# The feature tiles of a first FFN cut into chunks of 4, 4, 3, 3, 4, 4 in place of 4, 2, 4, 4, 4, 4

## The diff under test

The 22 tiles are divided otherwise: the second chunk has four tiles in place of two, and the third and fourth have three in place of four. The first, plain chunk and the last two stay as they are, and so do the number of chunks (six) and of output columns (48). A chunk of three seven-product tiles takes 15 bank uses; one place is then skipped, so that each output column still has two neighbouring banks from an even one on. The skipped place repeats the entry eight before it, so that whoever comes to that bank next waits for its last real use. `early` gives three columns to a chunk of three (before: to the chunk of two), two to the others. `down_part` now waits for both banks of a column where their last uses are of different kinds.

```diff
-CHUNKS = (4, 2, 4, 4, 4, 4)
+CHUNKS = (4, 4, 3, 3, 4, 4)
...
             BANK_USES += [(_what, _i - PLAIN) for _what in ("P6", "P1", "P7", "P5", "P4")]
+    if len(BANK_USES) % 2:
+
+        BANK_USES.append(BANK_USES[-8])
     B_DOWN.append(len(BANK_USES))
...
             def early(n):
-                return 3 if n == 2 else 2
+                return 3 if n == 3 else 2
 
             def down_part(c, j, first_f, end_f):
                 n, b, g = CHUNKS[c], B_DOWN[c] + 2 * j, G_DOWN[c] + j
                 if first_f == 0:
                     wait_bank(b)
+                    if BANK_USES[b - 8] != BANK_USES[b - 7]:
+                        wait_bank(b + 1)
                     pe.wait_ge(granule_split, g + 1)
```

## What the kernel has to compute

```python
D_MODEL, D_FF, SEQ = 1024, 2816, 1024          # 2816 = 22 feature tiles of 128

def swiglu_ffn(h, w_gate, w_up, w_down):
    return (jax.nn.silu(h @ w_gate) * (h @ w_up)) @ w_down

x = x + 0.5 * swiglu_ffn(rmsnorm(x, ffn1_norm), ffn1_w_gate, ffn1_w_up, ffn1_w_down)   # touched
h = rmsnorm(x, mix_norm)
proj = h @ w_in               # conv branch, q, k, v of three dilated head groups, two gates
...
x = x + (sigmoid(g_conv) * y_conv + sigmoid(g_attn) * y_attn) @ w_o
x = x + 0.5 * swiglu_ffn(rmsnorm(x, ffn2_norm), ffn2_w_gate, ffn2_w_up, ffn2_w_down)
return rmsnorm(x, final_norm)
```

## The kernel as it stood

| what | value |
|---|---|
| time, median of 3 runs | 868.43 us (867.12 to 868.46) |
| profiled execution, its own time | 868.03 us |
| its span, slowest core (core 3) | 866.3 us |
| PE busy | 839.1 us, 97% |
| PE weight load busy (overlaps PE) | 788.6 us, 91% |
| DVE busy | 669.6 us, 77% |
| ACT busy | 398.9 us, 46% |
| granted TensorE clock, all cores | 0.997 to 0.999 |

### Profiler output for the unedited kernel

How to read it: one execution, slowest core, us unless ns; L and a number is a source line. 1 busy time by engine, 2 the same in 40 slices (tenths; PEclk the granted TensorE clock), 3 DMA queues, 4 the chain that set the end, 5 groups by cost and what they waited for, 6 DMA issues and landing times.

```text
span 866.3 us, 12354 instructions; the slowest of 8 cores (863.3 to 866.3 us)
## 1 busy us (share of the span) xinstructions
PE 839.1 (97%) x4924; PEld 788.6 (91%) x4924; DVE 669.6 (77%) x959; ACT 398.9 (46%) x490; POOL 54.2 (6%) x43
## 2 busy tenths in 40 slices
PE   3999999999999999999999999999999999899997
PEld 2999999999999999999999989988997787888886
DVE  2889977886567757775776966967999986989986
ACT  4534423343133313341442344464233678698875
POOL 2400000000000000000000431100000003100000
PEclk9999999999999999999999999999999999999999
DMA  8220213123112411141114125557243476899993
GB/s 241 100 98 1 98 53 142 51 97 128 61 29 77 146 49 49 50 146 50 49 65 179 56 91 181 191 191 247 98 137 106 143 246 219 274 343 345 343 330 137
DMA packets 20937, 122.06 MB, mean 141 GB/s; under 512 B 2448, under 2 KB 2704, under 8 KB 9104
## 3 DMA queue, kind: packets, MB, share of 16 engines
q1 hardware_dynamic: 19872, 118.80, 40.1%
q10 hardware_dynamic: 864, 1.95, 0.7%
q0 software_dynamic: 144, 0.52, 0.2%
HBM read 120.74 MB, written 0.52 MB: 140 GB/s over the span
## 4 chain that ended last, share of the span: by engine, by line
PE 88%; DVE 5%; ACT 2%; DMA 2%; issue 1%; POOL 1%; SPq 0%; DVEq 0%; ACTq 0%
PE ps L563 11%; PE ps L564 11%; PE ps L565 11%; PE ps L644 9%; PE ps L645 9%; PE ps L641 9%; PE ps L593 9%; PE ps L595 9%; PE ps L597 9%; DVE w_lo L1404 3%; DMA x_t<-x_in 2%; POOL y L543 1%; ACT w_hi L1098 1%; PE ps L832 1%; DVE denom L1679 0%
## 5 line engine op out<-in xcount | busy, mean ns | idle before, releaser
L1084 ACT ACTIVATE w_hi<-raw 128x1024 fp32r<-128x1024 f32 (+1 forms) x109 | 100.7, 930 | 159.6 <-PE ps L641 67.9
L1395 DVE TENSOR_TENSOR w_lo<-raw,w_hi 128x1024 fp32r<-128x1024 f32 (+1 forms) x109 | 116.8, 1078 | 43.2 <-ACT w_hi L1084 42.7
L1098 ACT ACTIVATE w_hi<-raw 128x1024 fp32r<-128x1024 f32 x98 | 102.8, 1059 | 86.6 <-PE ps L563 79.8
L1404 DVE TENSOR_TENSOR w_lo<-raw,w_hi 128x1024 fp32r<-128x1024 f32 x98 | 120.8, 1252 | 26.8 <-ACT w_hi L1098 26.4
L593 PE MATMUL ps<-f_hi,w_hi 128*128 128x352 f32 x352 | 113.1, 323 | 1.2 <-DVE f_lo L1526 1.2
L595 PE MATMUL ps<-f_lo,w_hi 128*128 128x352 f32 x352 | 113.2, 322 | 0.0
L644 PE MATMUL ps<-h_lo,w_hi 128*128 128x352 f32 x288 | 92.9, 322 | 0.0
L645 PE MATMUL ps<-h_hi,w_lo 128*128 128x352 f32 x288 | 92.9, 322 | 0.0
L641 PE MATMUL ps<-h_hi,w_hi 128*128 128x352 f32 x288 | 92.8, 322 | 0.0
L597 PE MATMUL ps<-f_hi,w_lo 128*128 128x352 f32 x352 | 84.9, 323 | 0.0
L563 PE MATMUL ps<-h_hi,w_hi 128*128 128x288 f32 (+2 forms) x224 | 72.5, 324 | 0.0
(11 more groups left out here) (208 smaller groups left out, 1780.7 us busy)
## 6 DMA issues: line engine op xcount, KB each, us to landing
raw<-w_slabs SPq DMA_DIRECT2D x64, 1024.0 KB, 5.3
raw<-w_slabs SPq DMA_DIRECT2D x18, 768.0 KB, 5.0
late_raw<-w_slabs SPq DMA_DIRECT2D x13, 1024.0 KB, 13.5
last_raw<-w_slabs SPq DMA_DIRECT2D x11, 1024.0 KB, 18.3
raw<-w_slabs SPq DMA_DIRECT2D x18, 256.0 KB, 3.4
later_raw<-w_slabs SPq DMA_DIRECT2D x4, 1024.0 KB, 19.5
x_t<-x_in ACTq DMA_DIRECT2D x5, 352.0 KB, 14.8
x_t<-x_in SPq DMA_DIRECT2D x3, 352.0 KB, 14.6
```

What stands on the lines that cost most here:

```text
L1098: a.activation(ring_slab(w_hi, s), raw_slab(s), ACT.Copy).then_inc(slab_rounded, 1)
L1395: v.tensor_tensor(ringed(w_lo, first, n, wide), staged(d, at, n, wide), ringed(w_hi, first, n, wide).bitcast(F32), ALU.subtract).then_inc( ...
L1404: v.tensor_tensor(ring_slab(w_lo, s), raw_slab(s), ring_slab(w_hi, s).bitcast(F32), ALU.subtract).then_inc(slab_split, 1)
```

## A guess before measuring

The prediction took PE to bound the first FFN, with one 1.2 us wait in the two-tile chunk to save: 868.4 - 1.2 = 867.2 us. It forecast 867.1 us, 8 times in 10 between 866.0 and 868.6 us.

## Measured

The edit hardly moved the run time (-0.19%).

| | before | after |
|---|---|---|
| median, 16 runs each | 868.09 us | 866.25 us |
| time after over time before | | 0.9981 (95% interval 0.9974 to 0.9988) |
| profiled execution, its own time | 868.03 us | 865.86 us |
| its span, slowest core (core 3 in both) | 866.3 us | 864.1 us |

The ratio is worth 868.09 x 0.0019 = 1.65 us, by its interval 1.0 to 2.3 us (868.09 x 0.0012 and x 0.0026).

What follows compares the result with a forecast made beforehand.

Steps and rivals of the forecast that it cites:

- Where PE could gain or lose: First FFN, bound by PE: products, 22 tiles, 48 columns and six chunks stay, so only borders of chunks can gain or lose.
- The wait and its cover: Two-tile chunk's last hidden tile: 2.9 us of cover leaves a 1.2 us wait; three-tile chunks have 5.8 against 4.4 us.
- The banks: Odd chunk's second and third columns wait for readers of the last tile's early products; DVE reaches these in time, no new limit.
- The size: PE's single wait in the two-tile chunk, 1.2 us, goes and is saved on the path, 0.14%.
- the sum's 867.2 us: Whole kernel: the time before, 868.4 us, less the 1.2 us wait gives 867.2 us.
- The way to slower: Second chunk's third tile: weight load lands late, DVE stalls, PE waits some 3 us, about 870.2 us; chance of slower 0.09.

## Afterwards

### Why the prediction was right

**The main cause.** The kernel became faster because no chunk of two tiles is left. The down products of such a chunk cost PE 1.51 us of holes in its 410 us of first FFN from the first down product on, and those of a chunk of three cost nothing: from PE's first matmul on a hidden tile to its last, every core took 411.7 to 411.8 us before and 410.2 to 410.3 us after, and behind that stretch the slowest core had 371.7 us in both. These 1.5 us are 0.17% of the time, and the time fell by 0.19% (0.12% to 0.26%).

**Where PE could gain or lose: right.** The prediction said that no product, column or chunk is added or taken away, so that only the borders of chunks count. After the change no start of a matmul is late on any core from the first chunk's down products to the last one's.

**The wait and its cover: right.** It said that three early columns over one tile, 2.9 us, don't cover the making of the last hidden tile, and that three columns over two tiles, 5.8 us, would, with about 1.4 us to spare. The trace after has the tile ready 1.42 us ahead of need. That the figure agrees so closely is partly luck: it was counted from the moment when DVE takes up the last product, 0.2 us after PE's first down matmul (237.91 against 237.71 us), and the chain from there took 4.14 us in place of 4.4, with a weight split of 0.95 us in it in place of 1.22. With the chunk of two put into the fourth place the same hole of 1.5 us stood there; with only two early columns given to the three-tile chunks two holes of 0.66 us each came up and the stretch was 411.5 to 411.6 us. So the size of the chunk and the cover decide, not the place and not the division as such.

**The banks: right for the new division.** It said that the banks and the added semaphore waits would be no new limit, as DVE reads the last tile's early products in time. In the kernel after no start of PE is late, so none was. That the banks were a hidden limit of the old chunk of two, it didn't say.

**The size: too small by a fifth.** The term was taken as 1.2 us, the idle time that the trace shows for PE; the hole measured from start to start was 1.51 us. Matmuls of 352 columns start 0.16 us apart but are shown busy for 0.32 us, so the idle time lacks 0.16 us, and the first matmul after the wait held up its follower by another 0.11 us. The Trainium skill, page "Perfetto Trace Analysis", section "Tensor Engine Instruction (MATMUL, LD_WEIGHTS)", says that the profiler estimates the end of a TensorE instruction and does not observe it. How an end is made, no run here shows; the trace does show ends that lie 0.16 us behind the next start, so holes are read here from starts. Of the 0.95 us between the sum's 867.2 us and the measured 866.25 us this term is 0.3 us, and 0.3 us more is the time before, 868.4 us in the three runs it started from and 868.09 us in sixteen; the rest is within the interval.

**What the prediction didn't see.** It took the wait for the whole cost of a chunk of two. With that wait alone taken out of the kernel before (the chunk's first hidden tile used twice), only 0.5 of the 1.5 us came back: the stretch was 411.2 to 411.3 us, and PE lost 0.66 us and 0.36 us in two new holes, both behind PSUM banks that DVE had not yet emptied into `x_t`. PE's work in that stage is 15.4 us, whereas DVE was busy 19.3 of the 20.1 us that it needed from the last product to the last addition. How much of that is DVE's load and how much its order (a weight split ahead of the first addition) no run separates. With the wait gone and DVE's weight sums in that stage cut to an eighth of their columns, the stretch was 410.2 to 410.3 us, that of the changed kernel; with the sums cut and the wait kept, a hole of 1.31 us stayed. A fourth early column, the obvious smaller repair, brought the wait's hole from 1.51 to 0.55 us but the stretch only to 411.3 to 411.4 us. The forecast came out nevertheless, because a stage of three tiles cures both, which the prediction had not reckoned with and was lucky in: PE has 23.0 us of work there and DVE 18.3 us. The row that told of it was in the profile before, DVE busy 16.2 of the 17.2 us of that one stage.

**The way to slower: didn't happen.** It was that the second chunk, now of four tiles right behind the heavy plain chunk, would miss its weight sums. No matmul of those four tiles started late, and PE was busy without a break over 53.6 us there.

### What to carry to other kernels

Here work was cut into chunks with a fixed cost per chunk on a second engine (DVE's hidden-tile chain, eight additions and the next chunk's sums), and the smallest chunk set the loss. In such a kernel, compare both engines' busy time stage by stage, not over the span, where DVE's 77% hid a stage of 94%. Before a wait is put down as the gain of a change, look at what stands right behind it: removing one of two limits in the same stage gave back a third. And a hole of a pipelined engine is measured from start to start; the shown idle time was 1.2 us where 1.5 us was to be had.

### What the runs showed of the hardware

The first matmul after a hole is shown with 0.43 us in place of 0.32, and the next starts 0.27 us later in place of 0.16; this stood behind the waits of 1.24, 1.04, 0.39, 0.38 and 0.27 us, behind a hole that had no idle time of its own, and with the fourth early column even behind a start only 0.01 us late (147.80 us). Each of these cost 0.10 to 0.11 us on top, whatever its length. Not every late start did: with the wait and the sums both gone, starts up to 0.015 us late had nothing behind them. Why, no run here shows.
